# Delta rule on the 64x64 quarters of the array: another order of the matmuls in three lists

## What was changed

Two lists of (chunk a, head hh) get another order; the same matmuls are issued, with the same operands and outputs, in blocks of the same size.

```diff
 DIAG = [(q % 2, 2 * (q // 2) + q % 2) for q in range(DNH)] + [(q % 2, 2 * (q // 2) + 1 - q % 2) for q in range(DNH)]
-BY_HEAD = DIAG[0:DNH] + [(q % 2, 2 * (q // 2) + 1 - q % 2) for q in range(DNH)]
-BY_HALF = DIAG[0:DNH] + [(1 - q % 2, 2 * (q // 2) + q % 2) for q in range(DNH)]
+BY_HEAD = [x for q in range(0, DNH, 2) for x in DIAG[q:q + 2] + DIAG[DNH + q:DNH + q + 2]]
+BY_HALF = [x for q in range(0, DNH, 2) for x in DIAG[q:q + 2] + [(1, q), (0, q + 1)]]
```

## The program it belongs to

```python
kb = kc * bc[..., None]
A = jnp.where(strict, jnp.einsum('...id,...jd->...ij', kb, kc) * decay, 0.0)
rhs = jnp.concatenate([vc * bc[..., None], kb * jnp.exp(G)[..., None]], axis=-1)
sol = lax.linalg.triangular_solve(A, rhs, left_side=True, lower=True, unit_diagonal=True)
u_c, w_c = sol[..., :dv], sol[..., dv:]
qk = jnp.where(lower, jnp.einsum('...id,...jd->...ij', qc, kc) * decay, 0.0)
...
def step(state, xs):
    q_i, k_i, qk_i, u_i, w_i, cd_i = xs
    v_new = u_i - jnp.einsum('rbhcd,rbhde->rbhce', w_i, state)
    o = jnp.einsum('rbhcd,rbhde->rbhce', q_i, state) + jnp.einsum('rbhij,rbhje->rbhie', qk_i, v_new)
    state = state * cd_i + jnp.einsum('rbhcd,rbhce->rbhde', k_i, v_new)
    return state, o
```

## Baseline

| | |
|---|---|
| time, median of 3 runs | 2048.54 us (2048.47 to 2052.19) |
| the profiled execution | 2051.09 us, span 2049.5 us |
| mean granted clock of TensorE | 0.964 |
| TensorE matmul, busy | 1901.8 us, 93% |
| TensorE weight load, busy | 1379.2 us, 67% |
| VectorE, busy | 1322.8 us, 65% |
| ScalarE, busy | 1106.2 us, 54% |
| GpSimd, busy | 266.6 us, 13% |
| share of TensorE in the chain that ended last | 86% |

### Its profile

One profiled execution on the slowest core, in us unless ns is written; L12 is line 12 of the kernel. 1 busy time (PEld: TensorE's weight loads), 2 busy tenths in 40 slices (PEclk: granted clock), 3 DMA queues, 4 the chain that ended last, 5 costly groups with the idle time before them and its releaser, 6 DMA issues.

```text
span 2049.5 us, 34796 instructions
## 1 busy us (share of the span) xinstructions
PE 1901.8 (93%) x13744; PEld 1379.2 (67%) x13744; DVE 1322.8 (65%) x1529; ACT 1106.2 (54%) x1368; POOL 266.6 (13%) x229
## 2 busy tenths in 40 slices
PE   6999999899978989999789999999999999999993
PEld 6867764399968766764467676676767667676672
DVE  5533431355557423422279899998989989899995
ACT  3552112044425542112057887878788787877872
POOL 4603221220005403312100000000000000000001
PEclk9999999999988999999889999999999999999996
DMA  7520205694433321116669999999999999999971
GB/s 256 205 83 9 79 3 204 280 322 173 154 149 101 133 83 43 44 42 256 238 227 373 358 384 365 369 372 367 372 356 388 368 365 374 362 376 355 384 281 69
DMA packets 42082, 498.05 MB, mean 243 GB/s; under 512 B 5176, under 2 KB 5592, under 8 KB 13168
## 3 DMA queue, kind: packets, MB, share of 16 engines
q1 hardware_dynamic: 33504, 467.90, 59.6%
q0 software_dynamic: 8464, 28.53, 4.5%
HBM read 478.58 MB, written 17.83 MB: 242 GB/s over the span
## 4 chain that ended last, share of the span: by engine, by line
PE 86%; DVE 5%; issue 3%; ACT 3%; DMA 1%; POOL 1%; ACTq 0%; SPq 0%; DVEq 0%; POOLq 0%; another core or an unknown queue 0%
PE ps L905 85%; DVE M L1781 1%; DVE lo_ring L1778 1%; ACT M L1477 1%; PE ps L1432 1%; ACT w_hi L1477 1%; DVE M L1778 1%; DVE h L1781 1%; DMA ring<-in_w_in 1%; DVE M L1784 0%; ACT p_hi L1477 0%; ACT L1477 0%; DVE lnst L2029 0%; POOL lnst L771 0%; PE ps L1090 0%
## 5 line engine op out<-in xcount | busy, mean ns | idle before, releaser
L1778 DVE TENSOR_TENSOR lo_ring<-ring,w_hi 128x1024 fp32r<-128x1024 f32 x387 | 463.6, 1223 | 49.2 <-ACT w_hi L1477 46.8
L1477 ACT ACTIVATE w_hi<-ring 128x1024 fp32r<-128x1024 f32 x387 | 402.2, 1057 | 72.8 <-PE ps L905 71.8
L1778 DVE TENSOR_TENSOR lo_extra<-M,w_hi 128x1024 fp32r<-128x1024 f32 x288 | 349.0, 1224 | 39.0 <-ACT w_hi L1477 36.2
L905 PE MATMUL ps<-w_hi,xgh 128*96 128x512 f32 x896 | 357.5, 399 | 4.8 <-DVE lo_ring L1778 4.8
L905 PE MATMUL ps<-w_hi,xgl 128*96 128x512 f32 x896 | 354.8, 396 | 0.0
L1477 ACT ACTIVATE w_hi<-M 128x1024 fp32r<-128x1024 f32 x288 | 303.5, 1059 | 67.7 <-PE ps L905 67.7
L1477 ACT ACTIVATE M<-ps 128x512 f32<-128x512 f32 (+3 forms) x258 | 136.4, 538 | 354.3 <-PE ps L905 271.3
L905 PEld LDWEIGHTS ps<-M 64*64 64x64 f32 (+3 forms) x5458 | 180.5, 139 | 82.2 <-issue 67.0
L905 PE MATMUL ps<-M 64*64 64x64 f32 (+3 forms) x5458 | 212.8, 233 | 21.3 <-ACT M L1477 12.3
L1778 DVE TENSOR_TENSOR M<-M,ps 128x512 f32<-128x512 f32 (+2 forms) x176 | 108.4, 621 | 183.6 <-PE ps L905 151.0
L905 PE MATMUL ps<-lo_ring,xgh 128*96 128x512 f32 x576 | 226.7, 394 | 0.0
(11 more groups left out here) (190 smaller groups left out, 2746.7 us busy)
## 6 DMA issues: line engine op xcount, KB each, us to landing
ring<-in_moe_wg SPq DMA_DIRECT2D x41, 2048.0 KB, 8.4
ring<-in_moe_wu SPq DMA_DIRECT2D x32, 2048.0 KB, 8.7
M<-in_moe_wd SPq DMA_DIRECT2D x32, 2048.0 KB, 8.5
ring<-in_w_in SPq DMA_DIRECT2D x24, 2048.0 KB, 7.5
M<-in_moe_wu SPq DMA_DIRECT2D x24, 2048.0 KB, 9.5
ring<-in_moe_wd SPq DMA_DIRECT2D x24, 2048.0 KB, 9.0
M<-in_moe_wg SPq DMA_DIRECT2D x16, 2048.0 KB, 8.4
ring<-in_ffn_w SPq DMA_DIRECT2D x9, 2048.0 KB, 10.4
```

What stands on the lines that cost most here:

```text
L905: return t.matmul(o, a, b, start=start, stop=stop, skip_group_check=shared)
L1477: return nc.scalar.activation(o, i, func, **kw)
L1778: return v.tensor_tensor(o, a, b, op)
```

## Expected

TensorE was taken to bound the kernel where the change acts. Of 2.6 us a layer from better overlap, 1.8 was taken as kept, 3.6 for both layers, with nothing added, giving 2045.0 us, range 2041.5 to 2048.6.

## On the chip

About level: a run takes 0.4% less time than it did.

The kernel after takes 2042.30 us, median of 5 runs (2040.21 to 2043.79), beside 2052.16 for the kernel before (2048.47 to 2052.96, 5 runs). The ratio is 0.996, 95% interval 0.9947 to 0.9973, so by this estimate 8 us less, between 5.5 and 11; the two medians lie 9.9 us apart. A second set, of 5 runs beside 11 of before, gave 2040.40 against 2049.38, ratio 0.9954 (0.9941 to 0.9967).

What follows compares the result with a forecast made beforehand.

Steps and rivals of the forecast that it cites:

- TensorE bounds the stage, and the old order lost overlap where a run on two quarters was long: Delta rule stage: TensorE runs without a gap from 231.80 to 290.86 us; 0.3 to 0.5 us is left per 64 records.
- The size of that term: W rows, reads and state updates: 6.5 blocks at 0.4, 2.6 us a layer, of which 1.8 is kept.
- Key products gain little: Key products: 128 records in 3.72 us, mostly at a granted clock of 0.50, already close to four quarters at once.
- Nothing behind the stage would change the gain: Work after the delta rule stage: no slack to swallow the gain, as TensorE holds the chain there too; nothing is added.
- Neighbours that share columns might wait for each other: Reordered blocks: 416 records a layer fall back to 29 ns from about 24, 2052.6 us; slower by over 0.2%: 0.07.

## Review

### Why the range held the time, and where the reasoning fell short

The forecast was 3.6 us less, 2045.0 us, in a range of 2041.5 to 2048.6. Measured were 2042.3 us and a ratio of 0.996 (0.9947 to 0.9973), 8 us less. The main cause is the overlap of the four quarters, 2.1 us a layer or 4.3 in all, as forecast in kind; about as much again came from behind the stage, which the forecast put at nothing. That the range held is partly luck: it was wide enough to take in a gain twice the forecast one, and the second set of the same kernel, 2040.4 us, lies below it. The chance of 0.57 stood on a change within 0.2%, and 0.36 on the larger gain that came.

**TensorE bounds the stage, and the old order lost overlap where a run on two quarters was long: right, and the main cause.** Blocks of 64 records of state reads and w rows fell by 0.3 to 0.4 us each (the last reads from 1.56 to 1.16). The forecast gave a block with all four quarters busy 1.15 us, half of its time on two quarters plus a tail; it took 1.16, against 2.08 on two. Splitting the old runs of eight matmuls into runs of four was enough for nearly all of it (1.21). With the key products, the products of keys and queries at the start of the stage, left in the old order the whole gain was there (2041.16 against 2049.68 us).

**The size of that term: 1.8 us a layer forecast, 2.1 measured.** At the full clock the stretch from the first level of the triangular inverse to the branch products, the matmuls behind the stage, fell from 152.77 to 150.64 us. The forecast counted 2.6 us a layer in blocks and took 0.8 off for waits; the runs came out only about 0.5 short of the 2.6. Of layer 0's 2.1 us, 0.39 come from the first half, in spite of the wait behind its w rows and first state update: the wait ends with VectorE's work, and VectorE, which takes the w rows out of PSUM, starts 0.38 us sooner.

**Key products gain little: right, for another reason than given.** I had read them as already near four at once. At the full clock they end 0.72 us sooner in the new order (from the first growth matmul 4.37 us in place of 5.09), but VectorE's chain, not they, decides when the first inverse starts, and TensorE's wait there grows from 0.92 to 1.64 us. The new order for them alone gave a ratio of 0.9993 (0.9981 to 1.0006).

**Nothing behind the stage would change the gain: wrong.** The prediction said that nothing behind the stage has slack to swallow the gain, and so took the later work as fixed in length. The blocks explain 4.3 of some 8.5 us. The kernel before with 4.3 us of gate matmuls left out, and no new order, fell by 8.6 us too (2040.82 against 2049.38, ratio 0.9958 with 0.9946 to 0.9971, which is clear of 4.3 us), beside 9.0 for the changed kernel on the same chip. In four traces where state reads, w rows and updates take their old time and four where they run in runs of two or four, the work between the two delta rules is 2.7 us shorter on average (434.5 against 431.8); ahead of the stage and behind layer 1's the differences, 0.4 and 1.1 us, are within scatter. What differs between the layers is when TensorE's low clock falls, against the work: TensorE was busy at a granted clock of 0.50 for 26.4 us there with the old timing and 20.0 with the new, which is 2.4 to 2.9 us of time by estimate from the same matmuls at both levels (1.83 and 1.15 us, 2.04 and 1.13), enough for the 2.7. In the first traces of the two kernels it covered the first 5 us of layer 0's dense part before and 3 us after, 1.0 us of its length. Adding 4.3 us of matmuls to the changed kernel gave back about 6. That the time answers to an earlier start of the later work by more than the shift is shown by the times. That the shift is what moves the low clock is not: the traces of the two controls have 24.6 us (matmuls left out) and 19.9 us (matmuls added) of it between the layers, the reverse of what that would give. Why the later work gains stays open there.

**The low clock behind TensorE's wait in the middle of layer 0's delta rule (at 230 us) is not part of the gain.** The traces of the two kernels suggest it (1.83 us at a granted clock of 0.50 to 0.64 for what takes 1.15 at 1.00). A second execution of the unchanged kernel waited 2.30 us there and kept the full clock. It is scatter between executions, and worth 0.8 us a layer.

**Neighbours that share columns might wait for each other: they don't.** The prediction's count of them was off: by the new lists a matmul never shares its columns with the one just ahead of it, and every second one shares its rows. With eight matmuls in a row on two quarters of common columns (reads) or common rows (w rows), the last reads and the u products with w rows took 1.56 and 3.43 us, as with diagonal pairs; one block, a state update with outputs behind it, took 1.90 us in place of 1.74, for a reason that stays open. The Trainium skill, TensorEngine Tiling, Key Properties, states that tiles work independently and can load weights and multiply at the same time. The matmul times agree, with 2.08 us for 64 records on two quarters and 1.16 on four.

### What to carry to other kernels

Order small matmuls so that a row of them on the same part of the array is short: runs of two or four on a pair of 64x64 quarters gave all or nearly all of the overlap, runs of eight about half. Look at what ends the wait behind a block before counting its gain, and at several executions before crediting a stretch of low clock. In this kernel a shift of 4.3 us was worth 8.6, with no new order at all, so the same shift made by other means is the control that tells how much of a result is the change's own.

### What the runs showed of the hardware

Matmuls of different quarters don't start in the order of the program. In the kernel before, growth matmuls on the diagonal quarters (223.12 us) start ahead of the last w rows, issued before them on the other two (223.17). The Trainium skill, TensorE: Matmul & The Clock Gate, Part 3: Packing small matmuls — row/col tiling, states for overlapping tiles that matmuls start and end strictly in program order. This trace differs for the start, and here the measurement decides. It fits with the old order getting part of the overlap, if the second run of a block begins before the first is done; no run here shows that inside a block.

Over four quarters the records of the changed reads follow each other at 17 ns on average (64 in 1.09 us, from 293.22 to the gate matmuls at 294.31), against 30 ns on the diagonal ones (128 in 3.88 us, from 184.81 to the gate matmuls at 188.69).

The mean granted clock was 0.965 in the profiled execution after and 0.964 before: the mean doesn't show how much of the low clock falls on work, and about 3 us between the layers go with that.
